# Rounded products for the meta rows of the values and for the sums of the keys' squares

**Profile.** The page is one execution under the profiler, slowest core; times in us unless marked ns, Lnnn a source line. Parts: engine busy times, 40 slices in busy tenths (PEclk is TensorE's granted clock), DMA queues, the critical chain, the costliest instruction groups (busy, mean ns, idle before and its releaser), DMA issues.

```text
span 953.3 us, 18522 instructions
## 1 busy us (share of the span) xinstructions
PE 933.8 (98%) x7276; PEld 876.1 (92%) x7276; DVE 576.7 (60%) x1444; ACT 479.9 (50%) x947; POOL 323.3 (34%) x257
## 2 busy tenths in 40 slices
PE   9999999999999999999999999999999999999998
PEld 7998999999998999989998889998899988998787
DVE  4235522554235621466698589856898568986782
ACT  6335713464235613376437665346562565526852
POOL 2442244233341244225624242522344223442500
PEclk9999999999999999999999999999999999999999
DMA  7522232432234221211534815247143562327303
GB/s 213 182 75 68 72 106 73 123 121 89 70 93 153 89 89 52 89 24 45 150 94 119 226 47 167 90 138 220 49 144 91 159 199 78 125 84 218 104 12 106
DMA packets 144615, 105.92 MB, mean 111 GB/s; under 512 B 10754, under 2 KB 135860, under 8 KB 144464
## 3 DMA queue, kind: packets, MB, share of 16 engines
q1 hardware_dynamic: 134536, 100.19, 34.9%
q10 hardware_dynamic: 9992, 4.54, 1.9%
HBM read 91.99 MB, written 16.79 MB: 114 GB/s over the span
## 4 chain that ended last, share of the span: by engine, by line
PE 85%; DVE 9%; issue 2%; ACT 2%; DMA 1%; POOL 1%; SPq 0%; DVEq 0%; ACTq 0%; POOLq 0%
PE pp L1298 21%; PE pp L1300 21%; PE pp L1299 21%; PE pS L1408 2%; PE pO L1640 2%; PE pO L1636 2%; PE pT_ L1626 2%; DVE s_in L2355 1%; PE pO L1587 1%; PE pS L1559 1%; PE pO L1463 1%; PE pO L1462 1%; PE pp L1350 1%; PE pS L1597 1%; PE pT_ L1432 1%
## 5 line engine op out<-in xcount | busy, mean ns | idle before, releaser
L711 POOL TENSOR_TENSOR w_lo_buf<-w_raw_buf,w_hi_buf 128x512 fp32r<-128x512 f32 x214 | 279.1, 1336 | 470.2 <-ACT w_hi_buf L787 285.3
L1298 PE MATMUL pp<-h_hi,w_hi_buf 128*128 128x280 f32 (+2 forms) x1248 | 375.8, 301 | 1.6 <-issue 1.6
L1300 PE MATMUL pp<-h_hi,w_lo_buf 128*128 128x280 f32 (+2 forms) x1248 | 362.7, 291 | 0.0
L1299 PE MATMUL pp<-h_lo,w_hi_buf 128*128 128x280 f32 (+2 forms) x1248 | 362.1, 290 | 0.0
L1298 PEld LDWEIGHTS pp<-h_hi,w_hi_buf 128*128 128x128 f32 x1248 | 234.8, 188 | 10.0 <-issue 7.8
L1299 PEld LDWEIGHTS pp<-h_lo,w_hi_buf 128*128 128x128 f32 x1248 | 234.9, 188 | 4.2 <-issue 3.3
L1300 PEld LDWEIGHTS pp<-h_hi,w_lo_buf 128*128 128x128 f32 x1248 | 235.1, 188 | 0.0
L787 ACT ACTIVATE w_hi_buf<-w_raw_buf 128x2048 fp32r<-128x2048 f32 (+1 forms) x55 | 104.2, 1894 | 49.3 <-DMA w_raw_buf<-in_w_ssm_in 31.5
L1826 DVE TENSOR_TENSOR x<-x,pp 128x272 f32<-128x272 f32 (+2 forms) x120 | 53.0, 442 | 78.1 <-PE pp L1300 77.3
L1298 PE MATMUL pp<-og_hi,w_hi_buf 128*128 128x280 f32 (+2 forms) x256 | 75.1, 293 | 2.8 <-DVE x L1826 1.7
L1300 PE MATMUL pp<-og_hi,w_lo_buf 128*128 128x280 f32 (+2 forms) x256 | 74.4, 291 | 0.0
(11 more groups left out here) (372 smaller groups left out, 1644.5 us busy)
## 6 DMA issues: line engine op xcount, KB each, us to landing
w_raw_buf<-in_w_attn_in SPq DMA_DIRECT2D x16, 1024.0 KB, 5.3
w_raw_buf<-in_w_ssm_in SPq DMA_DIRECT2D x16, 1024.0 KB, 6.0
w_raw_buf<-in_w_attn_out SPq DMA_DIRECT2D x8, 1024.0 KB, 5.2
s_in<-in_state_ssm SPq DMA_DIRECT2D x32, 256.0 KB, 4.2
out<-s_in SPq DMA_DIRECT2D x32, 256.0 KB, 3.4
w_raw_buf<-in_w_ssm_out SPq DMA_DIRECT2D x8, 1024.0 KB, 6.6
seg<-a_scratch SPq DMA_DIRECT2D x12, 512.0 KB, 5.3
w_raw_buf<-in_w_attn_in SPq DMA_DIRECT2D x8, 512.0 KB, 6.3
```

The source lines that it names most:

```text
L711: ins = pool.tensor_tensor(low_buf(n)[:, piece], raw[n % RAW_SLOTS][:, piece], high_buf(n)[:, piece].bitcast(F32), ALU.subtract)
L1298: pe.matmul(dst, hi[:, k, cols], a_hi[:, k, tk], start=(k == 0), stop=False)
L1299: pe.matmul(dst, hi[:, k, cols], a_lo[:, k, tk], start=False, stop=False)
L1300: mm = pe.matmul(dst, lo[:, k, cols], a_hi[:, k, tk], start=False, stop=(k == depth - 1))
```

**Old kernel.**

- median of the runs: 955.59 us
- the profiled execution's own time: 955.14 us
- its span: 953.3 us
- TensorE busy: 933.8 us (98%)
- VectorE busy: 576.7 us (60%)
- ScalarE busy: 479.9 us (50%)
- GpSimd busy: 323.3 us (34%)
- granted TensorE clock, mean: 0.999

**Computes.**

```python
def rmsnorm(x, w):
    xf = x.astype(jnp.float32)
    y = xf * lax.rsqrt(jnp.mean(xf * xf, axis=-1, keepdims=True) + EPS)
    return (y * w.astype(jnp.float32)).astype(x.dtype)
...
    k = rmsnorm(k.reshape(b, L, N_KV_HEADS, HEAD_DIM), k_norm_w)
...
    p = jnp.exp(s - m)
    p = p / (jnp.sum(p, axis=-1, keepdims=True) + jnp.exp(sink - m))
    return jnp.einsum('...kgqs,...skd->...qkgd', p.astype(v.dtype), v)
```

**Change tried.** The 16 meta rows of the values are padded with zeros to 128 rows and rounded with the other blocks, so the first block of the prompt (c = 1) uses the six rounded products that the blocks after it use. In groups 1 to 3 the squares of the keys are split into a rounded part (ScalarE) and a remainder (VectorE), and each half of the tokens is summed by two rounded products with ones. Group 0 keeps its float32 sums.

```diff
--- before.py
+++ after.py
@@ -268,6 +268,8 @@
         kn, kT, kq, vT = (at(n, [P, T]) for n in ("kn", "kT", "kq", "vT"))
         sq = [at(n, [P, SLOTS]) for n in ("sq0", "sq1", "sq2", "sq3")]
         ksq, rk = (at(n, [P, T], offset=where[f"sq{i}"]) for n, i in (("ksq", 2), ("rk", 3)))
+        ksq_hi = at("ksq_hi", [P, T], F32R, offset=where["sq0"])
+        ksq_lo = at("ksq_lo", [P, T], F32R, offset=where["sq1"])
         tok = at("tok", [P, 8, P])
         kc = at("kc", [P, DEC_B, P])
         kcT = at("kcT", [P, DEC_B, P])
@@ -278,8 +280,9 @@
         pT = at("pT", [P, 8 * P])
         pT_hi = at("pT_hi", [P, 8 * P], F32R, offset=where["pT"])
         pT_lo = at("pT_lo", [P, 8 * P], F32R)
-        tok_hi = at("tok_hi", [P, 4, P], F32R)
-        tok_lo = at("tok_lo", [P, 4, P], F32R)
+        tok_hi = at("tok_hi", [P, 5, P], F32R)
+        tok_lo = at("tok_lo", [P, 5, P], F32R)
+        ones_r = at("ones_r", [P, P], F32R)
         qs = at("qs", [P, P])
         qs_sq = at("qs_sq", [P, P])
         o_rows = at("o_rows", [P, P])
@@ -373,6 +376,8 @@
         w_hi, w_lo = sem("w_hi"), sem("w_lo")
         p_done, p_evac = sem("p_done"), sem("p_evac")
         par_tr, par_ready, ones_ready = sem("par_tr"), sem("par_ready"), sem("ones_ready")
+        tok_zero = sem("tok_zero")
+        ksq_high, ksq_low = sem("ksq_high"), sem("ksq_low")
         tok_high, tok_low, pt_low = sem("tok_high"), sem("tok_low"), sem("pt_low")
         x_tr, x_ready, h_ready = sem("x_tr"), sem("x_ready"), sem("h_ready")
         high_x = sem("high_x")
@@ -690,6 +695,7 @@
             pool.memset(eps[:, 0:1], EPS).then_inc(ones_ready, 1)
             pool.memset(eps[:, 1:2], EPS * P).then_inc(ones_ready, 1)
             pool.memset(c_own[:, :], 0.0).then_inc(c_zero, 1)
+            pool.memset(tok[:, 4, :], 0.0).then_inc(tok_zero, 1)
             for i in range(2):
                 pool.memset(sm[i][:, :], 0.0).then_inc(sm_zero, 1)
             done = [0]
@@ -894,9 +900,6 @@
                                    ACT.Copy).then_inc(pt_ready, 1)
                 elif c == 0:
                     act.activation(pT[0:16, 0:P], fT[0:16, 0:P], ACT.Copy).then_inc(pt_ready, 1)
-                elif c == 1:
-                    act.activation(pT[0:16, 0:512], fT[0:16, 0:512], ACT.Copy)
-                    act.activation(pT[:, 512:1024], fT[:, 512:1024], ACT.Copy).then_inc(pt_ready, 1)
                 else:
                     act.activation(pT_hi[:, 0:1024], fT[:, :], ACT.Copy).then_inc(pt_ready, 1)
 
@@ -905,7 +908,7 @@
                 act.wait_ge(tok_ready, s + 1)
                 if s:
                     act.wait_ge(pv_done, UNITS * s)
-                act.activation(tok_hi[:, :, :], tok[:, 0:4, :], ACT.Copy).then_inc(tok_high, 1)
+                act.activation(tok_hi[:, :, :], tok[:, 0:5, :], ACT.Copy).then_inc(tok_high, 1)
 
             def copy_rows(s):
 
@@ -938,6 +941,10 @@
                 act.activation(ksq[:, :], kn[:, :], ACT.Square).then_inc(ksq_ready, 1)
                 if s:
                     split_hi()
+                    if s == 1:
+                        act.activation(ones_r[:, :], ones[:, :], ACT.Copy)
+                    act.wait_ge(ksq_ready, s + 1)
+                    act.activation(ksq_hi[:, :], ksq[:, :], ACT.Copy).then_inc(ksq_high, 1)
 
                 act.wait_ge(kct_tr, s + 1)
                 act.activation(kcT[:, :, :].rearrange("p b j -> p (b j)"), fT[:, :], ACT.Copy,
@@ -953,6 +960,8 @@
                 act.wait_ge(tok_tr, s + 1)
                 if s:
                     act.wait_ge(kv_out, 16 * 18 * s)
+                else:
+                    act.wait_ge(tok_zero, 1)
                 act.activation(tok[:, 0:4, :].rearrange("p c d -> p (c d)"), fT[:, 0:512], ACT.Copy)
                 act.activation(tok[0:16, 4, :], fT[0:16, 512:640], ACT.Copy)
                 act.activation(tok[:, 6, :], fT[:, 768:896], ACT.Copy)
@@ -1425,8 +1434,8 @@
                 else:
                     p, lead = sm[v % 2], P - N_META if c == 1 else 0
                     pe.wait_ge(sm_zero, 2)
-                    if 3 * s + c > 2:
-                        pe.wait_ge(pt_low, 3 * s + max(c, 2) - 2)
+                    if 4 * s + c > 1:
+                        pe.wait_ge(pt_low, 4 * s + c - 1)
                     for j in range(BANDS):
                         a = 2 * P * j
                         pe.transpose(fT[0:P - lead, j * P:(j + 1) * P], p[:, a + lead:a + P], ident)
@@ -1451,16 +1460,13 @@
                 elif c == 0:
                     mm = pe.matmul(pO[:, 0, 0:P], tok[0:16, 4, :], pT[0:16, 0:P], start=True, stop=True)
                 else:
-                    if c == 1:
-                        pe.matmul(pO[:, 0, :], tok[0:16, 4, :], pT[0:16, 0:512], start=True, stop=False)
-                        mm = pe.matmul(pO[:, 0, :], tok[:, 0, :], pT[:, 512:1024], start=False, stop=True)
-                    else:
-                        pe.wait_ge(tok_low, s + 1)
-                        for n, (t, p) in enumerate(((tok_hi, pT_hi), (tok_lo, pT_hi), (tok_hi, pT_lo))):
-                            if n == 2:
-                                pe.wait_ge(pt_low, 3 * s + c - 1)
-                            pe.matmul(pO[:, 0, :], t[:, c - 2, :], p[:, 0:512], start=(n == 0), stop=False)
-                            mm = pe.matmul(pO[:, 0, :], t[:, c - 1, :], p[:, 512:1024], start=False, stop=(n == 2))
+                    pe.wait_ge(tok_low, s + 1)
+                    before = 4 if c == 1 else c - 2
+                    for n, (t, p) in enumerate(((tok_hi, pT_hi), (tok_lo, pT_hi), (tok_hi, pT_lo))):
+                        if n == 2:
+                            pe.wait_ge(pt_low, 4 * s + c)
+                        pe.matmul(pO[:, 0, :], t[:, before, :], p[:, 0:512], start=(n == 0), stop=False)
+                        mm = pe.matmul(pO[:, 0, :], t[:, c - 1, :], p[:, 512:1024], start=False, stop=(n == 2))
                 mm.then_inc(pv_done, 1)
 
             def turn_rows(s):
@@ -1492,9 +1498,15 @@
                     pe.wait_ge(soft_a, UNITS * s)
                 else:
                     pe.wait_ge(p_evac, tile_done("kv", 0, 1))
+                if s:
+                    pe.wait_ge(ksq_low, s)
                 for half in range(2):
-                    mm = pe.matmul(pS[:, half, 0:HALF], ones[:, :], ksq[:, half * HALF:(half + 1) * HALF],
-                                   start=True, stop=True)
+                    tk = slice(half * HALF, (half + 1) * HALF)
+                    if s:
+                        pe.matmul(pS[:, half, 0:HALF], ones_r[:, :], ksq_hi[:, tk], start=True, stop=False)
+                        mm = pe.matmul(pS[:, half, 0:HALF], ones_r[:, :], ksq_lo[:, tk], start=False, stop=True)
+                    else:
+                        mm = pe.matmul(pS[:, half, 0:HALF], ones[:, :], ksq[:, tk], start=True, stop=True)
                 mm.then_inc(kss_done, 1)
                 tile_of("q", s, 0)
                 tile_of("q", s, 1)
@@ -1884,13 +1896,13 @@
             def low_tok(s):
 
                 dve.wait_ge(tok_high, s + 1)
-                dve.tensor_tensor(tok_lo[:, :, :], tok[:, 0:4, :], tok_hi[:, :, :].bitcast(F32),
+                dve.tensor_tensor(tok_lo[:, :, :], tok[:, 0:5, :], tok_hi[:, :, :].bitcast(F32),
                                   ALU.subtract).then_inc(tok_low, 1)
 
             def low_pT(s, u):
 
                 v = UNITS * s + u
-                if ORDER[u] in (0, 1, 5):
+                if ORDER[u] in (0, 5):
                     return
                 dve.wait_ge(pt_ready, v + 1)
                 dve.wait_ge(pv_done, v)
@@ -1902,6 +1914,9 @@
                     scaled(kn, "kv", s, 0)
                 scaled(vT, "kv", s, 1, (1,) if s else (0, 1))
                 if s:
+                    dve.wait_ge(ksq_high, s)
+                    dve.tensor_tensor(ksq_lo[:, :], ksq[:, :], ksq_hi[:, :].bitcast(F32),
+                                      ALU.subtract).then_inc(ksq_low, 1)
                     for t in range(8):
                         add_out(s - 1, t)
```

**Outcome.** Slower: a run takes 1.8% more time than it did.

The changed kernel takes 973.43 us (median of five runs, 972.39 to 974.28) against 955.59 us before. One of the five runs before was slow (1718.46 us) and is left out of the ratio, which is 1.0177 with a 95% interval of 1.0152 to 1.0202 (the two medians alone give 1.0187). So the kernel is slower, and whether by more than 2% is not decided. The profiled execution took 972.66 us with a span of 970.8 us.

What follows compares the result with a forecast made beforehand. TensorE, busy for 98% of the span, was taken to bound the kernel: 955.6 - 4.2 (savings) + 14.7 (stands) = 966.1 us, with about 1 us for restarts 967 us, between 961 and 973.

Steps and rivals of the forecast that it cites:

- TensorE bounds the kernel there: Where the change acts, TensorE is busy 98% of the span, so savings and waits on it count in full.
- The value products of the first block: Meta-block value product and its neighbour on TensorE: 2.10 us become 1.38 us, saving 0.72 us a group, 2.9 us in four.
- the sums of squares: On TensorE, 0.94 us become 0.50 us as four rounded products; three groups save 1.3 us.
- the expected 4.2 us: Total TensorE saving claimed from the value products and the sums of squares together: 4.2 us.
- the rounded product would wait for nothing new: The new remainder of the probabilities falls where VectorE has slack, so nothing was counted for it.
- The stand of group 1: TensorE fills the other output-projection bank, then stands until the first is free at about 125.1 us: 6.3 us.
- The chain: Group 1: weight rounding ends 123.05 us, then ones 0.2, squares 0.65, subtraction about 0.75 us, first add; bank free about 125.1 us.
- The stands of groups 2 and 3: TensorE stands from 227.1 us until the bank is free near 231.3 us: 4.2 us; group 3 repeats group 2.
- The subtraction: VectorE subtracts the rounded squares before emptying the first output-projection bank: about 0.75 us, between one and two adds of 0.45 us.
- about 1 us for starting again after three stands: Allowance for TensorE restarting after its three stands: about 1 us, raising 966.1 to 967 us.
- slower matmuls behind the stands: Stands would slow the matmuls that follow them; named only for times above the range, with no size given.

**Why the prediction came out as it did.**

The prediction said 967 us, slower, within 961 to 973 us; the kernel took 973.43 us, against 955.59 us before, 0.4 us above the top of that range. The direction and the cause of the stands were right; the size was short by 6.4 us. The slow matmuls behind the stands make 5.1 us of that, stands longer than forecast 1.1 us.

The main cause of the loss is where the remainder of the squares was put: in VectorE's order ahead of the first emptied bank of the output projection, while its input stands in ScalarE's order behind a rounding of weights. TensorE stood idle for 6.24, 4.77 and 4.77 us in groups 1 to 3 (these are the stands), and ran at half clock behind each stand. With nothing changed but the subtraction moved behind the sixth tile of the output projection, the kernel took 951.1 us: 22.3 us less, and 4.0 us less than the kernel before, which took 955.12 us in the same rounds.

Point by point:

- That TensorE bounds the kernel there, so that its savings count in full, was right. The value products of the first block were to save 0.72 us a group, and the sums of squares 0.44 us in three. With the meta rows rounded and the sums of squares left in float32, a group is 0.71 to 0.73 us shorter; with both parts and the subtraction moved, so that no stand is left, 1.15 us. The 4.0 us by which that kernel is faster (955.12 - 951.1) agree with the expected 4.2 us, but the start of its trace alone differs by 1.1 us, so the groups are the better evidence.
- That the rounded product would wait for nothing new was right: with only the meta rows rounded no new wait of TensorE appears, and the kernel took 951.46 us.
- The stand of group 1 was put at 6.3 us and is 6.24 us. The chain was right piece by piece, each within 0.1 us: behind the rounding of weights the ones 0.20 us, squares 0.57 us, subtraction 0.74 us, first add 0.37 us. Luck had a part: GpSimd, whose work the prediction did not consider, had ended 0.11 us before this subtraction began.
- The stands of groups 2 and 3 were put at 4.2 us each and are 4.77 us. The subtraction was priced at 0.75 us; there it takes 1.45 us, in a stretch where GpSimd makes the remainders of weights. Together the two stands were put 1.1 us too short.
- The step that failed is the term "about 1 us for starting again after three stands", which rested on no row. It measured 6.1 us. The start itself has some 0.4 us of it; for the rest, the granted clock fell from 1.00 to 0.50 in the stands or just behind them, and nearly all of the 15, 24 and 16 matmuls there started 0.233 us apart in place of 0.128 us. The prediction named slower matmuls behind the stands as what could lift the time above its range, and gave them no place in the sum. With TensorE kept busy by matmuls that serve nothing while it waits, the clock stayed at 1.00 and the kernel took 966.7 us, 6.7 us less. That this lies near the predicted 967 us is chance in part: the 1.1 us missing in the stands and the 1 us put down for starting again make up for each other.

The Trainium skill says on the page TensorE: Matmul & The Clock Gate, section What's actually happening, that "the default state is throttled, and activity releases the throttle", with the two levels 1.2 and 2.4 GHz. The trace agrees: granted 0.50 from 122 to 126 us, in and behind the first stand, full speed again from about 127 us with TensorE at work, and 1.00 throughout where the stand was filled with matmuls.

**What to carry to other kernels.**

An operation in an engine's fixed order holds back all that stands behind it. Before one is put ahead of the operation that frees a buffer, follow its input to its place in the other engine's order; here six tiles later the same instruction cost nothing that could be seen. Ask also what a third engine does beside it: the same subtraction took 0.74 us or twice that, by what GpSimd had under way. Price a stand of a dense TensorE with the half-speed matmuls that may follow it: here the slow stretches added 6.1 us to 15.8 us.

**What the runs showed of the hardware.**

The clock does not fall behind every stand. Behind stands of 6.24, 4.77 and 4.77 us it fell; with the squares rounded by ScalarE ahead of its second rounding of weights it fell behind one of 3.54 us and not behind two of 2.4 us. In the case of 3.54 us TensorE was already at work again: it began at 121.63 us, and its slow starts begin at 122.64 us. It was the same behind the third stand of the changed kernel, where TensorE began at 351.96 us and the starts 0.233 us apart begin at 352.35 us. The length of a stand alone does not decide. In the second layer of the changed kernel the granted clock is 0.50 from 922.32 to 925.70 us, behind an idle time of only 1.69 us:

```profile
922.26 1.96 PE L1638 MATMUL pT_<-seg,xdt 128*64 128x128 f32 x16 [1.69 <-issue]
```

One and the same subtraction of 128 x 560 elements takes 0.74 us or about twice that. VectorE's and GpSimd's timelines in the changed kernel (the first GpSimd row is four passes, the other two one pass each):

```profile
122.05 0.74 DVE L1918 TENSOR_TENSOR ksq_lo<-ksq,ksq_hi 128x560 fp32r<-128x560 f32 x1 [7.22 <-ACT ksq_hi L947]
...
235.23 1.45 DVE L1918 TENSOR_TENSOR ksq_lo<-ksq,ksq_hi 128x560 fp32r<-128x560 f32 x1 [5.04 <-ACT ksq_hi L947]
...
117.00 4.94 POOL L717 TENSOR_TENSOR w_lo_buf<-w_raw_buf,w_hi_buf 128x512 fp32r<-128x512 f32 x4 [10.14 <-PE pp L1309]
...
234.82 1.25 POOL L717 TENSOR_TENSOR w_lo_buf<-w_raw_buf,w_hi_buf 128x512 fp32r<-128x512 f32 x1
...
236.05 1.76 POOL L717 TENSOR_TENSOR w_lo_buf<-w_raw_buf,w_hi_buf 128x512 fp32r<-128x512 f32 x1
```

The short one began when GpSimd had ended (117.00 + 4.94 = 121.94 us). The long one began inside a pass of GpSimd (234.82 + 1.25 = 236.07 us) and ended 0.61 us behind that pass; the next pass took 1.76 us in place of about 1.26 us. The Trainium skill, on the page GPSIMD Engine Reference, section Specifications, says that GpSimd shares its SBUF interfaces with VectorE, with contention for VectorE's instructions that have two SBUF inputs. The rows above agree. But with the squares rounded ahead of the weights it took 1.82 us in group 1 and 0.74 us in groups 2 and 3, each time beside GpSimd's work, so being side by side is not enough. Group 2 of that kernel:

```profile
231.84 0.74 DVE L1918 TENSOR_TENSOR ksq_lo<-ksq,ksq_hi 128x560 fp32r<-128x560 f32 x1 [3.38 <-ACT ksq_hi L946]
...
231.84 1.88 POOL L717 TENSOR_TENSOR w_lo_buf<-w_raw_buf,w_hi_buf 128x512 fp32r<-128x512 f32 x1
```

Here the subtraction began as one pass gave way to the next, and the new pass was the one that took longer. The traces of all kernels with this subtraction fit one reading: the one that comes while the other is under way waits for its end. Five subtractions began inside a pass; they took 1.45 to 1.82 us and ended 0.6 us behind the end of that pass. The other seven began with no pass under way or between two, and took 0.73 or 0.74 us. No run was made to test this reading.
